# Sparse mixer: scores in one product, two heads' sums side by side in products of 256 columns

### What does this kernel compute?

```python
def masked_softmax(s, mask):
    s = jnp.where(mask, s, NEG_INF)
    m = jnp.max(s, axis=-1, keepdims=True)
    e = jnp.where(mask, jnp.exp(s - m), 0.0)
    return e / jnp.maximum(jnp.sum(e, axis=-1, keepdims=True), 1e-30)

def nsa(h, w_in, w_o, k_cmp, v_cmp, k_slc, v_slc, k_win, v_win):
    # 16 heads in 4 groups that share keys and values, 64 wide; two blocks of 128 queries; 15 compressed keys
...
        s = jnp.einsum('bgrqd,bgnd->bgrqn', qb, k_cmp, preferred_element_type=f32)
        p_cmp = masked_softmax(s, cmp_end[None, :] <= t[:, None])
        o_cmp = jnp.einsum('bgrqn,bgnd->bgrqd', p_cmp.astype(v_cmp.dtype), v_cmp)
...
        o_slc = jnp.einsum('bgrqm,bgqmd->bgrqd', p.astype(v_slc.dtype),
                           vs.reshape(B, G, QB, n_sel * SLC_BLOCK, hd))
...
        o_win = jnp.einsum('bgrqk,bgkd->bgrqd', masked_softmax(s, wmask).astype(vw.dtype), vw)
        out = gb[..., 0:1] * o_cmp + gb[..., 1:2] * o_slc + gb[..., 2:3] * o_win
```

### What does the change do?

An item's scores for both branches are one product over keys of both branches. The sums of values are made for two heads together: the values are doubled side by side (`val2`, `vc2`, 128 columns of weights, by GpSimd at the start of the stage), the moving operand is two heads' `prT` (256 columns), and of the output ScalarE reads the upper 64 rows for one head and the lower 64 rows for the other, in two copies instead of one. The compressed scores are kept in a zero-filled array of twice the size, each head's 32 rows in its own half (four copies of 32 partitions for one of 128), so that one product over 64 rows serves two heads. `UNREAD` is (0, 0), so `unread` issues nothing.

```diff
@@ -2518,7 +2518,7 @@
 
 
 
-HEADS_BUFS = 4
+HEADS_BUFS, UNREAD = 4, (0, 0)
 
 
 def nsa(k):
@@ -2536,10 +2536,12 @@
     pr = view(6144, HEADS_BUFS, 512)
     prT = view(8192, HEADS_BUFS, 512)
     small = view(10240, HEADS_BUFS, 16)
-    csT = [view(10304 + 512 * n, NG, P) for n in range(TT)]
+    csT = [big[:, 23040 + 1024 * n:24064 + 1024 * n].rearrange("p (g e q) -> p g e q", g=NG, e=2) for n in range(TT)]
     cs = [view(11328 + 256 * n, NH, 16) for n in range(TT)]
     cst = [big[:, 12352 + 64 * n:12416 + 64 * n] for n in range(TT)]
     cs4 = [view(12480 + 512 * n, NH, 32) for n in range(TT)]
+    val2 = big[:, 20480:22528].rearrange("p (t g n) -> p t g n", t=TT, n=2 * HD)
+    vc2 = view(22528, NG, 2 * HD)
     keys_c = big[:, 15104:15104 + P + NCMP * NG]
     project_columns(k, KC, lambda act, f, ps: act.activation(qT[:, f, :], ps, ACT.Copy, scale=float(HD) ** -0.5),
                     [(mask, k.dram["mask"]), (cmask, k.dram["cmask"])], entry=SplitEntry(k, other_columns(k)), ahead=1)
@@ -2554,7 +2556,7 @@
     two = lambda ap, qt: ap[:, 0:2 * wide(qt)].rearrange("p (b n) -> p b n", b=2)
     split = k.w.split_before(first)
     k.w.split_to = first + 2
-    names = "c_scored c_maxed c_exped c_picked c_turned c_kept c_dve gated scored dve minned exped scaled weighed turned back summed stored"
+    names = "doubled cleared c_scored c_maxed c_exped c_picked c_turned c_kept c_dve gated scored dve minned exped scaled weighed turned back summed stored"
     with stage(k, names) as (s, block):
         @block.sync
         def _(sp):
@@ -2580,10 +2582,8 @@
                 nk = wide(qt)
                 if i >= 4:
                     pe.wait_ge(s["exped"], 2 * (i - 3))
-                for b in range(2):
-                    last = pe.matmul(score_bank(i)[:, b * nk:(b + 1) * nk], qT[rows(h), h // 2, queries(qt)],
-                                     k.kT[rows(h), 4 * b + h // NR, 0:nk], start=True, stop=True)
-                last.then_inc(s["scored"], 1)
+                pe.matmul(two(score_bank(i), qt), qT[rows(h), h // 2, queries(qt)], k.kT[rows(h), h // NR::4, 0:nk],
+                          start=True, stop=True).then_inc(s["scored"], 1)
 
             def turn(i):
                 qt, h = items[i]
@@ -2591,30 +2591,36 @@
                 if i >= 2:
                     pe.wait_ge(s["back"], i - 1)
                 else:
-                    pe.wait_ge(s["c_kept"], i + 1)
+                    pe.wait_ge(s["c_kept"], NR * (i + 1))
                 for n in range(2 * wide(qt) // P):
                     last = pe.transpose(k.ps[:, 6 + i % 2, n * P:(n + 1) * P], pr[:, i % HEADS_BUFS, n * P:(n + 1) * P], k.ident[:, :])
                 last.then_inc(s["turned"], 1)
 
-            def values(i):
+            def values(p):
+
+
+                i = 2 * p
                 qt, h = items[i]
-                g, j, nk = h // NR, h % NR, wide(qt)
-                pe.wait_ge(s["back"], i + 1)
-                if i == 0:
-                    pe.wait_ge(s["gated"], TT)
-                if i == NH:
-                    pe.wait_ge(s["c_kept"], TT)
-                if i >= 4 and i % 2 == 0:
-                    pe.wait_ge(s["stored"], i // 2 - 1)
-                out = k.ps[rows(h), (i // 2) % 2, 0:P]
-                pe.matmul(out, k.vc[32 * j:32 * j + 32, HD * g:HD * g + HD], csT[qt][32 * j:32 * j + 32, g, :],
-                          start=True, stop=False)
+                g, nk = h // NR, wide(qt)
+                pe.wait_ge(s["back"], i + 2)
+                if p == 0:
+                    pe.wait_ge(s["doubled"], TT + 1)
+                if p >= 2:
+                    pe.wait_ge(s["stored"], p - 1)
+                out = k.ps[:, p % 2, 0:2 * P].rearrange("p (e q) -> p e q", e=2)
+                m = i % HEADS_BUFS
                 for b in range(2):
                     for kt in range(qt + 1):
-                        last = pe.matmul(out, k.val[:, kt, 256 * b + HD * g:256 * b + HD * g + HD],
-                                         prT[:, i % HEADS_BUFS, b * nk + kt * P:b * nk + kt * P + P], start=False,
-                                         stop=b == 1 and kt == qt)
-                last.then_inc(s["summed"], 1)
+                        pe.matmul(out, val2[:, kt, NG * b + g],
+                                  prT[:, m:m + 2, b * nk + kt * P:b * nk + kt * P + P], start=b == 0 and kt == 0, stop=False)
+                pe.wait_ge(s["c_kept"], NR * (TT - qt))
+                j = slice(32 * (h % NR), 32 * (h % NR) + 64)
+                pe.matmul(out, vc2[j, g], csT[qt][j, g], start=False, stop=True).then_inc(s["summed"], 1)
+
+            def unread(b, n):
+                hi = k.w.part(first, 0, 0)
+                for _ in range(n):
+                    pe.matmul(k.ps[:, b, :], hi[:, 0:P], hi, start=True, stop=True)
 
             compressed(1)
             compressed(0)
@@ -2629,16 +2635,20 @@
             pe.wait_ge(s["c_maxed"], 1)
             score(0)
             score(1)
+            unread(5, UNREAD[0])
             pe.wait_ge(s["c_maxed"], 2)
             compressed_turn(0, 1)
             compressed_turn(1, 0)
             for i in range(n_items + 3):
                 if i + 2 < n_items:
                     score(i + 2)
+                if i == 1:
+                    pe.wait_ge(s["gated"], TT)
+                    unread(1, UNREAD[1])
                 if 1 <= i <= n_items:
                     turn(i - 1)
-                if i >= 3:
-                    values(i - 3)
+                if i >= 4 and i % 2 == 0:
+                    values((i - 4) // 2)
 
         @block.vector
         def _(v):
@@ -2671,7 +2681,10 @@
 
             def keep(n, qt):
                 v.wait_ge(s["c_turned"], n + 1)
-                v.tensor_copy(csT[qt], k.ps[:, 6 + n, :].rearrange("p (g q) -> p g q", g=NG)).then_inc(s["c_kept"], 1)
+                v.wait_ge(s["cleared"], TT)
+                for j in range(NR):
+                    r = slice(32 * j, 32 * j + 32)
+                    v.tensor_copy(csT[qt][r, :, j % 2], k.ps[r, 6 + n, :].rearrange("p (g q) -> p g q", g=NG)).then_inc(s["c_kept"], 1)
 
             st = Steps(v, s["dve"])
             for i in range(n_items + 1):
@@ -2701,6 +2714,14 @@
 
         @block.gpsimd
         def _(pool):
+            for qt in range(TT):
+                pool.memset(csT[qt], 0.0).then_inc(s["cleared"], 1)
+            blocks = lambda ap: ap.rearrange("p (g n) -> p g n", n=HD)
+            for tt in range(TT):
+                pool.tensor_copy(val2[:, tt].rearrange("p g (e n) -> p g e n", e=2),
+                                 bc(blocks(k.val[:, tt, :]).unsqueeze(2), [P, 2 * NG, 2, HD])).then_inc(s["doubled"], 1)
+            pool.tensor_copy(vc2.rearrange("p g (e n) -> p g e n", e=2),
+                             bc(blocks(k.vc).unsqueeze(2), [P, NG, 2, HD])).then_inc(s["doubled"], 1)
             for i in range(n_items):
                 qt, h = items[i]
                 m = i % HEADS_BUFS
@@ -2734,14 +2755,17 @@
                     qt, h = items[j]
                     act.wait_ge(s["turned"], j + 1)
                     if j >= HEADS_BUFS:
-                        act.wait_ge(s["summed"], j - HEADS_BUFS + 1)
+                        act.wait_ge(s["summed"], (j - HEADS_BUFS) // 2 + 1)
                     act.activation(prT[:, j % HEADS_BUFS, 0:2 * wide(qt)], k.ps[:, 6 + j % 2, 0:2 * wide(qt)],
                                    ACT.Copy).then_inc(s["back"], 1)
                 j = i - 5
                 if j >= 0 and j % 2 == 0 and j + 1 < n_items:
                     qt, h = items[j]
-                    act.wait_ge(s["summed"], j + 2)
-                    act.activation(oT[:, h // 2, queries(qt)], k.ps[:, (j // 2) % 2, 0:P], ACT.Copy).then_inc(s["stored"], 1)
+                    act.wait_ge(s["summed"], j // 2 + 1)
+                    for e in range(2):
+                        last = act.activation(oT[rows(e), h // 2, queries(qt)], k.ps[rows(e), (j // 2) % 2, e * P:(e + 1) * P],
+                                              ACT.Copy)
+                    last.then_inc(s["stored"], 1)
             k.w.split_hi(act, first + 1)
     project_rows(k, ahead=1, late=ln_loads(k, 10, "10"), entry=SplitEntry(k, oT))
```

### What does the profiler show before the change?

How to read it: one execution, slowest core, us unless ns; L and a number is a source line. 1 busy time by engine, 2 the same in 40 slices (tenths; PEclk the granted TensorE clock), 3 DMA queues, 4 the chain that set the end, 5 groups by cost and what they waited for, 6 DMA issues and landing times. The chain is left out here.

```text
span 3528.8 us, 64696 instructions
## 1 busy us (share of the span) xinstructions
PE 3299.8 (94%) x20998; PEld 2943.4 (83%) x20998; DVE 2230.9 (63%) x4463; ACT 1789.5 (51%) x3654; POOL 1162.7 (33%) x1211
## 2 busy tenths in 40 slices
PE   7997999998899998998999999987989889999998
PEld 7987898997599876996789999986679868899997
DVE  7966687888577543779445555555358784455555
ACT  5556545448544544547444444454355564444443
POOL 2243021226022004377633333300206786233332
PEclk9999999999999999999999999998699999999999
DMA  5540587882287443440555555543034315555554
GB/s 180 182 138 27 198 325 262 310 311 101 91 301 266 165 162 120 161 167 0 173 168 183 189 182 188 203 137 106 1 134 162 116 42 186 167 188 184 185 185 154
DMA packets 163284, 590.86 MB, mean 167 GB/s; under 512 B 18628, under 2 KB 19268, under 8 KB 162888
## 3 DMA queue, kind: packets, MB, share of 16 engines
q1 hardware_dynamic: 143984, 521.95, 43.5%
q10 hardware_dynamic: 19160, 67.18, 5.0%
HBM read 588.00 MB, written 1.06 MB: 167 GB/s over the span
## 5 line engine op out<-in xcount | busy, mean ns | idle before, releaser
L319 PEld LDWEIGHTS ps<-hT,parts 128*128 128x128 f32 x12864 | 1599.0, 194 | 82.0 <-DVE parts L143 37.5
L319 PE MATMUL ps<-hT,parts 128*128 128x256 f32 x12864 | 1615.8, 285 | 50.0 <-DVE parts L143 28.0
L143 DVE TENSOR_TENSOR parts<-ring,parts 128x512 fp32r<-128x512 f32 x1752 | 1167.2, 701 | 557.5 <-ACT parts L138 547.8
L138 ACT ACTIVATE parts<-ring 128x512 fp32r<-128x512 f32 x1930 | 1156.3, 628 | 576.9 <-PE ps L319 546.8
L319 PE MATMUL ps<-parts,gatedT 128*128 128x512 f32 x4128 | 1011.2, 397 | 8.0 <-DVE parts L143 8.0
L319 PEld LDWEIGHTS ps<-parts,gatedT 128*128 128x128 f32 x4128 | 765.0, 190 | 175.6 <-POOL gatedT L1057 8.3
L1193 POOL TENSOR_TENSOR gatedT<-acted,iota 128x256 fp32r<-128x256 f32 x264 | 165.3, 626 | 1412.5 <-PE ps L319 1198.6
L1164 ACT ACTIVATE acted<-ps 128x256 f32<-128x256 f32 x264 | 101.9, 386 | 589.1 <-PE ps L319 589.1
L143 POOL TENSOR_TENSOR parts<-ring,parts 128x512 fp32r<-128x512 f32 x178 | 227.8, 1302 | 373.2 <-ACT parts L138 372.7
L1196 POOL TENSOR_TENSOR gatedT<-acted,gatedT 128x256 fp32r<-128x256 f32 x264 | 314.1, 1190 | 20.7
L1177 DVE TENSOR_TENSOR acted<-acted,big 128x256 f32<-128x256 f32 x176 | 74.9, 425 | 362.2 <-ACT acted L1164 362.2
(11 more groups left out here) (338 smaller groups left out, 2189.6 us busy)
## 6 DMA issues: line engine op xcount, KB each, us to landing
ring<-wts SPq DMA_DIRECT2D x965, 512.0 KB, 3.3
big<-mod_wts ACTq DMA_DIRECT2D x112, 512.0 KB, 5.0
big<-rows SPq DMA_DIRECT2D x15, 512.0 KB, 5.3
big<-mod_bias ACTq DMA_DIRECT2D x14, 512.0 KB, 4.2
big<-mod_rows SPq DMA_DIRECT2D x4, 512.0 KB, 5.1
big<-peer_keys SPq DMA_DIRECT2D x2, 1024.0 KB, 5.4
x<-x_in SPq DMA_DIRECT2D x1, 1024.0 KB, 5.2
big<-s_bc ACTq DMA_DIRECT2D x4, 256.0 KB, 3.2
```

What stands on the lines that cost most here:

```text
L138: act.activation(self.part(n, half, 0), self.raw(n, half), ACT.Copy).then_inc(self.hi_done, 1)
L143: v.tensor_tensor(self.part(n, half, 1), self.raw(n, half), self.part(n, half, 0).bitcast(F32), ALU.subtract).then_inc(self.lo_done, 1)
L319: last = pe.matmul(out, a(x), b(y), start=start and x + y == 0, stop=stop and x == 1)
```

### How long did it take before?

| what | value |
|---|---|
| time, median of 3 runs | 3503.03 us (3496.56 to 3557.55) |
| time of the profiled execution | 3530.66 us |
| span of the profiled execution | 3528.8 us |
| mean granted TensorE clock | 0.965 |
| TensorE matmul busy | 3299.8 us (94%) |
| VectorE, ScalarE, GpSimd busy | 2230.9, 1789.5, 1162.7 us |
| items of the sparse mixer | about 2462 to 2575 us of the span |

### What was predicted before the run?

TensorE's time was taken to set the heads stage of some 115 us: 27 (clock in the wide half, fewer products included) + 5 (narrow half) - 4 (copies) = 28 us saved, 3475 us, between 3458 and 3503.

### Did it help?

New time over old: 0.998, so close to no change.

The kernel after takes 3495.93 us (median of 20 executions, 3491.22 to 3498.47), the kernel before in the same comparison 3508.04 us (median of 20, 3495.37 to 3559.40). The ratio is 0.998, with a 95% interval of 0.9973 to 0.9986: about 7 us less. The ratio leaves out the seven executions of before near 3556 us, which the comparison counts as disturbed; over all twenty on each side the medians differ by 12.1 us and the means by 25.7 (3521.5 and 3495.9).

The account below looks back on a forecast made before the run.

Parts of the forecast that it names:

- the wide half of the kernel before at 1.2 GHz: Sparse mixer heads: 16 items of 256 keys at granted clock 0.50, 5.56 us an item; narrow half at 1.00.
- 27 us to be had from items at 2.4 GHz: Wide half: about 10 of 16 items save 2.7 us each against 5.56, the fewer products counted in it.
- a wide half that stays slow after the change: Case in which only the wide half keeps the slow clock: about 3496 us; no chance of its own given.
- the clock would be back within the first items: Wide half of the heads stage: the change brings 2.4 GHz within the first items, a wide item then about 2.8 us.
- value products 128 weight columns wide: Heads stage: value products 128 wide instead of 64, with compressed ones 64 rows deep instead of 32, expected to bring 2.4 GHz.
- 11 us for fewer products (6 wide, 5 narrow): Half as many score, value and compressed products: 0.4 us a wide item at 1.2 GHz, 0.3 us a narrow one.
- 4 us lost to the copies: Stage start: VectorE has 8 x 0.68 instead of 2 x 0.68 us before the first transposes, 4 us on the path.
- the first items stay slow: Wide half: the first items keep the slow clock, so only about 10 of 16 save 2.7 us each.

### Why was the prediction right in direction and wrong in size?

The forecast was 28 us less, 3475 us, between 3458 and 3503. It was 3495.9 us, 7 us less by the ratio of the runs. The time fell inside the range and the kernel got faster, but by a quarter of what was forecast.

**The main cause, and the step that failed.** The prediction took the wide half of the kernel before at 1.2 GHz as its normal pace: 5.56 us an item, and 27 us to be had from items at 2.4 GHz, nearly all of it the clock's. That was read from one profile, in which the slow clock lasted 72 us. It is not what most timed executions do. A second profile of the unchanged kernel had the clock back after 24 us, and the stage took 94.4 us for 116.4. With TensorE's waits at the start of the stage filled by products that nobody reads, the unchanged kernel ran the stage at 2.4 GHz throughout, in 84.3 us instead of 116.4, and took 3498.3 us with executions only 3.5 us apart. Thirteen of the twenty executions of before took 3495 to 3511 us, 3501.7 in the middle, so the clock had at most some 12 us left to give there, and in the middle 3.4. A sign of it stood in the table of before: the profiled execution took 3530.66 us, 27.6 us more than the median of 3503.03, about the whole of the gain that was forecast from it.

The other seven executions of before took 3554 to 3559 us, 56 to 61 us above the filled kernel. With them the mean of before is 3521.5 us and that of after 3495.9, 25.7 us less. None of the seven was profiled; that their slow clock lies in this stage is inferred from the filled kernel, which had no such execution among ten. That 25.7 comes near the forecast is luck: the prediction had every execution slow by some 27 us, and none of it spoke of a scatter. Luck it is, too, that 3496 us was the prediction's time for a wide half that stays slow after the change; in the profile of after it was at 2.4 GHz from 2482 us on.

**That the clock would be back within the first items.** It was: after 20 us of slow clock in the profile of after, and no execution of after took more than 3498.5 us, where before had 7 of 20 above 3554 us. The reason that was given is refuted. The prediction put it down to value products 128 weight columns wide, where they had 64. With that part alone put into the kernel before, four of six executions took more than 3557 us and the fastest had a slow stretch of 48 us. The merged score products are not the reason either: alone they left 4 of 12 executions above 3515 us. All of the change but the merged scores gave 12 executions within 8 us (3494.6 to 3502.7), where the unchanged kernel on the same chip had 11 of 24 above 3515. The longer start is not needed for it: with one copy in place of the four, all six executions, few as they are, took 3489 to 3494 us. What is left is the value side without its width: two heads' columns in one product of 256, eight value records in a row for every second item, and compressed products over 64 rows. Which of these does it, and by what mechanism, was not separated and stays open.

**11 us for fewer products (6 wide, 5 narrow).** Near in size, from a wrong mix. With equal start and full clock in both kernels the stage took 76.3 us for 84.3, so the products are worth 8.0 us. The wide item fell from 3.02 to 2.61 us at 2.4 GHz, the narrow one from 1.94 to 1.70. The prediction shared the gain between scores and values; the scores gave next to nothing (an item of 3.01 us for 3.02 when they alone were merged in the kernel before), and the rest came from values, from the compressed part, and from an overlap that was not foreseen (below). The narrow half is no longer TensorE's alone: in places it waits for GpSimd's scaled rows, 0.3 to 1.1 us at a time, and once 0.77 us for ScalarE's copy. That this is why the stage gained 8.0 us and not the 10 that the items promise is likely and not shown.

**4 us lost to the copies.** Right within a microsecond. The copy of the compressed scores became four of 32 partitions, 2.84 us instead of 0.68 each time, twice. With one copy again, and half of the compressed part left out, the stage took 80.8 us for 84.2 and the kernel 3492.4 us for 3495.9: 3.4 and 3.5 us.

**A term that had no price.** That the first items stay slow only took items out of the gain from the clock; against a kernel whose clock is mostly high it is a loss. It is 4.5 us: the one copy's 80.8 us became 76.3 when the waits at the start were filled too. Filling the waits of the kernel after without removing the copies gave nothing (3496.2 us); the clock then fell in the next wait, 2.6 us long, behind the second set of copies.

So the measured outcome is small because the products' 8.0 us are almost all given back at the start, 3.4 to copies and 4.5 to the slow clock: the stage of after lasts 84.2 us, the stage of before with a full clock 84.3. What remains against before is mostly that before, too, has slow stretches, of varying length, and after has only a short one: 3.4 us against the thirteen faster executions, some 58 against the other seven. Some 2 to 3 us of the 7 seem not to be the stage's at all: with stages of 84.2 and 84.3 us the profiles of after and of the filled kernel still differ by 2.6 us, behind the stage, where short slow stretches fall differently.

**A busy TensorE at half its clock.** TensorE showed a busy share of 100% for some 70 us at 0.50 in the first profile of before, and the same program had the full clock back after 24 us in another execution. The Trainium skill, "TensorE: Matmul & The Clock Gate", section "Part 1: The HAM clock gate (the "warmup" mystery)", says of the gate that "activity releases the throttle". By that a TensorE that works without a gap would soon have 2.4 GHz, and the measurement decides: here it can take 72 us. The same page warns under "Seeing it yourself" that on trn2 the gate has been seen stuck for over 50 us, with a ratio of a quarter; here it was 72 us in one kernel and 48 us in another, at one half.

### What carries over to other kernels?

Before a gain is read from a slow clock in one profile, compare the profiled execution's time with the median of the timed ones: a difference as large as the gain means that the profile is not the kernel that will be timed. Look for the wait just ahead of the stretch; filling it was worth within 2.4 us as much as rewriting the stage, and it tells what the clock costs. Look at every execution and not only at the middle: the unchanged kernel had 7 of 20 some 58 us slow and the changed one had none, which is more than the 7 us between the others. Splitting one VectorE copy by partitions into four made it four times as long, and at the head of a pipeline that was on the path.

### What did the runs show of the hardware?

- The granted clock fell to one half among short TensorE bursts: in after at 2461.8 us, behind waits of 1.02 and 0.75 us; in before at about 2468 us, behind 1.01, 0.75 and 2.71 us. In the kernel before with two waits filled, where no wait of more than 0.74 us was left, it stayed at 1.00. It came back at very different times in the same program: after 24 and after 72 us of work with hardly a gap.
- Two products over 64 rows, in different halves of the array and into different PSUM banks, ran at the same time. Timeline of after, where the compressed product of one pair meets the score product of an item:

```profile
2503.31 0.48 PE L2618 MATMUL ps<-big 64*128 64x256 f32 x1
2503.32 0.69 PE L2585 MATMUL ps<-big 64*128 64x512 f32 x1
...
2503.63 0.38 PE L2618 MATMUL ps<-big 64*128 64x256 f32 x1
2503.85 0.59 PE L2585 MATMUL ps<-big 64*128 64x512 f32 x1
```

  From 2503.31 to 2504.37 us, when the transposes begin, both are done in 1.06 us; one after the other, when both use the same rows, they take 1.49 us (2497.87 to 2499.36). Every second pair of heads has it: such a pair takes 5.01 us, the others 5.44. The Trainium skill, "TensorEngine Tiling (Array Packing)", section "Key Properties", says that tiles of the array can load and multiply in parallel; by that rule, the trace agrees.
- Twice the columns in half the products saves little where products follow each other: at 2.4 GHz two records of 512 columns took 1.05 us and four of 256 took 1.06 (scores); eight of 256 took 1.82 us (2496.05 to 2497.87) and sixteen of 128 took 2.02 (values of two heads).
- A VectorE copy from PSUM takes its time by elements in a partition and not by partitions: 0.71 us for 32 x 512, 0.68 for 128 x 512.
